# Scan scaling loads issued by GpSimd, first weights in two parts, two end tiles combined on VectorE

**Trace summary.** How to read it: one execution, slowest core, us unless ns; L and a number is a source line. 1 busy time by engine, 2 the same in 40 slices (tenths; PEclk the granted TensorE clock), 3 DMA queues, 4 the chain that set the end, 5 groups by cost and what they waited for, 6 DMA issues and landing times.

```text
span 1874.8 us, 28117 instructions
## 1 busy us (share of the span) xinstructions
PE 1782.6 (95%) x8558; PEld 1436.3 (77%) x8558; DVE 1044.2 (56%) x1292; ACT 868.6 (46%) x1123; POOL 232.6 (12%) x330
## 2 busy tenths in 40 slices
PE   7999999999999999679999969989999999999996
PEld 5888888888887777467887847768888888888862
DVE  3114555541111344552454665369999999999945
ACT  3232332321123555312232231168888888888844
POOL 0111121211110000000000003112121111111100
PEclk9999999999999999889999989999999999999998
DMA  6242323331234323574323352669999999999838
GB/s 242 98 123 102 121 76 120 120 118 62 95 125 145 110 91 130 191 254 155 113 90 107 99 180 79 214 243 425 393 387 385 392 390 386 389 389 383 319 131 312
DMA packets 116667, 388.33 MB, mean 207 GB/s; under 512 B 23809, under 2 KB 31233, under 8 KB 92034
## 3 DMA queue, kind: packets, MB, share of 16 engines
q1 hardware_dynamic: 92754, 323.65, 46.7%
q0 software_dynamic: 23856, 63.93, 9.3%
HBM read 335.21 MB, written 69.14 MB: 216 GB/s over the span
## 4 chain that ended last, share of the span: by engine, by line
PE 84%; DVE 6%; DMA 6%; issue 2%; ACT 2%; SPq 1%; DVEq 0%; ACTq 0%; POOLq 0%
PE ps L874 44%; PE ps L1165 19%; PE ps L1188 9%; PE ps L1033 2%; PE ps L968 2%; PE ps L1121 2%; PE ps L995 1%; PE ps L1046 1%; PE ps L1139 1%; DMA a_n<-arena 1%; PE ps L1175 1%; DMA arena<-in_w_in 1%; PE ps L984 1%; DVE wgt_l L1605 1%; DMA arena<-y_n 1%
## 5 line engine op out<-in xcount | busy, mean ns | idle before, releaser
L874 PE MATMUL ps<-act_h,wgt_h 128*128 128x512 f32 x768 | 306.9, 400 | 37.9 <-DVE arena L1767 24.4
L1253 ACT ACTIVATE act_h<-arena 128x1024 fp32r (+2 forms) x292 | 293.3, 1014 | 90.7 <-PE ps L1188 38.4
L1989 DVE TENSOR_TENSOR act_l<-arena,act_h 128x1024 fp32r<-128x1024 f32 x256 | 307.3, 1221 | 15.2 <-ACT act_h L1253 7.6
L874 PE MATMUL ps<-act_l,wgt_h 128*128 128x512 f32 x768 | 302.8, 394 | 0.0
L874 PE MATMUL ps<-act_h,wgt_l 128*128 128x512 f32 x768 | 302.5, 394 | 0.0
L1253 ACT ACTIVATE arena<-ps 128x512 f32<-128x512 f32 (+5 forms) x245 | 143.3, 603 | 333.4 <-PE ps L874 264.3
L1253 ACT ACTIVATE wgt_h<-arena 128x1024 fp32r (+3 forms) x220 | 222.1, 1034 | 93.8 <-PE ps L874 39.0
L1605 DVE TENSOR_TENSOR wgt_l<-arena,wgt_h 128x1024 fp32r<-128x1024 f32 (+2 forms) x92 | 102.4, 1144 | 292.3 <-ACT wgt_h L1253 288.1
L874 PE MATMUL ps<-wgt_h,act_h 128*128 128x512 f32 (+1 forms) x640 | 250.2, 391 | 4.5 <-DVE wgt_l L1605 4.5
L1253 ACT ACTIVATE arena<-arena 128x512 f32<-128x512 f32 (+4 forms) x131 | 75.0, 585 | 368.8 <-DVE arena L1647 121.3
L874 PE MATMUL ps<-wgt_h,act_l 128*128 128x512 f32 (+1 forms) x640 | 244.1, 381 | 0.0
(11 more groups left out here) (178 smaller groups left out, 2480.7 us busy)
## 6 DMA issues: line engine op xcount, KB each, us to landing
arena<-in_expert_w_gate SPq DMA_DIRECT2D x64, 1024.0 KB, 9.5
arena<-in_expert_w_up SPq DMA_DIRECT2D x64, 1024.0 KB, 9.8
arena<-in_expert_w_down SPq DMA_DIRECT2D x64, 1024.0 KB, 8.8
arena<-in_w_in SPq DMA_DIRECT2D x13, 2048.0 KB, 9.5
z_t<-arena POOLq DMA_DIRECT2D x56, 256.0 KB, 2.3
arena<-z_t SPq DMA_DIRECT2D x40, 256.0 KB, 3.2
arena<-y_n SPq DMA_DIRECT2D x16, 512.0 KB, 7.7
kv_n<-arena POOLq DMA_DIRECT2D x24, 256.0 KB, 2.2
```

The lines of the kernel that those rows point to most:

```text
L874: ins = pe.matmul(out, left(x, k), right(y, k), start=k == 0 and (x, y) == (0, 0), stop=k == KC - 1 and x == 1)
L1253: return act.activation(out, in_, f, **kw)
L1989: dve.tensor_tensor(dst[:, w * c:w * (c + 1), :], arrived(src, m, b, slice(w * c, w * (c + 1))), f(high[:, w * c:w * (c + 1), :]), ALU.sub ...
```

**Old kernel.**

| what | value |
|---|---|
| median of 3 runs | 1875.2 us (1872.19 to 1878.42) |
| the profiled execution, and its span | 1876.47 us, 1874.8 us |
| TensorE busy | 1782.6 us, 95% |
| VectorE, ScalarE, GpSimd busy | 56%, 46%, 12% |
| first pass of weights starts | 23.77 us |
| last store of a scaled scan tile lands | 852.28 us |
| TensorE clock in 780 to 800 and 820 to 840 us | 0.67 and 0.77 of full |
| last store of expert rows lands | 1826.60 us |
| DMA share in 1840 to 1860 us | 1.01 |

**Computes.**

```python
def reference(x, p, ...):
    z = x @ w_in[i]
    gq, gk, gv, glr, gr, sq, sk, sv, ga, gb = ...        # slices of z
    a = gla_mixer(gq, gk, gv, glr, gr, ...)              # scan; o * rsqrt(mean(o^2)) * norm_g * silu(gr)
    b = swa_mixer(sq, sk, sv, swa_sinks[i], rel_table)
    gate_a = jax.nn.sigmoid(ga + branch_gate_b[i, 0])
    gate_b = jax.nn.sigmoid(gb + branch_gate_b[i, 1])
    merged = gate_a * (a @ w_branch_gla[i]) + gate_b * (b @ w_branch_swa[i])
    x1 = layer_norm(DEEPNORM_ALPHA * x + merged @ w_out[i], ln1_g[i], ln1_b[i])
    y = hier_moe(x1, ...)                                # each token: two weighted expert rows
    ple = (p[i] @ w_ple[i]) * jax.nn.sigmoid(x1 @ w_ple_gate[i] + ple_gate_b[i])
    x = layer_norm(DEEPNORM_ALPHA * x1 + y + ple, ln2_g[i], ln2_b[i])
```

**Change tried.** At the start the first weight slice comes in two loads, after the second and the fourth token tile; the first slice's passes go by halves of the tokens, and the last four token tiles are transposed between its passes. Behind the scan, GpSimd issues the loads of the tiles to be scaled (`fin_o`, `fin_r`) beside their stores; SyncE issues the gates without them, the second branch slice is loaded during the scan, four of the eight late operand pieces are split between passes, and each tile is scaled one gating later. At the end all tiles of the residual are loaded before the last expert rows are stored, and the expert rows of tiles 6 and 7 are weighted and added by VectorE and normalised after tile 0.

```diff
+        SUMMED = NT - 2
+        ORDER = (0, NT - 2, NT - 1) + tuple(range(1, SUMMED))
+        ya = (zn, zo)
...
             for t in range(NT):
                 sp.dma_start(x_nat[t], tile(x, t)).then_inc(x_ld[t], 16)
-            load_slice(0, cols(w_in, C_SQ))
+                if t == 1:
+                    sp.dma_start(raw[:, 0, 0:KC // 2, :], w_first[:, 0:KC // 2, :]).then_inc(ln_ld, 16)
+                if t == NT // 2 - 1:
+                    sp.dma_start(raw[:, 0, KC // 2:KC, :], w_first[:, KC // 2:KC, :]).then_inc(w_loaded, 16)
...
                 if t == NT - 2:
                     for q in range(7, 10):
                         load_b(q)
+                    load_slice(S_WS + 1, cols(a["w_branch_swa"][0], SL))
                 if t == NT - 1:
                     for q in range(10, 12):
                         load_b(q)
+                    sp.wait_ge(gu_mm, 2 * NT)
+                    for i, h, c, j, m in list(half_order())[0:2]:
+                        load_gate(KC, 0, i, h, c, j, m)
                 gla_store(t)
...
-            for i, h, c, j, m in half_order():
-                load_gate(KC, 0, i, h, c, j, m)
-                if (i, h, c) == (0, 0, 1):
-                    sp.dma_start(ng_bc, bcast(a["gla_norm_g"], D)).then_inc(gu_ld, 16)
-                    sp.wait_ge(go_st, 16 * (NT + 1))
...
-                    for t in range(2):
-                        load_fin(t)
-                    load_slice(S_WS + 1, cols(a["w_branch_swa"][0], SL))
-                    for q in range(12, 2 * KC):
-                        load_b(q)
-                elif i == 0 and 4 * h + c > 1:
-                    load_fin(4 * h + c)
+            for q in range(12, 2 * KC):
+                load_b(q)
+            sp.wait_ge(go_st, 16 * (NT + 1))
+            sp.dma_start(ng_bc, bcast(a["gla_norm_g"], D)).then_inc(gu_ld, 16)
+
+            for n, (i, h, c, j, m) in enumerate(half_order()):
+                if n > 1:
+                    load_gate(KC, 0, i, h, c, j, m)
...
+            for t in range(2):
+                pool.dma_start(fin_r[t], r_d[t * P:(t + 1) * P, :]).then_inc(o_ld[t], 16)
+            pool.wait_ge(go_st, 16 * (NT + 1))
+            for t in range(2):
+                pool.dma_start(fin_o[t], o_d[t * P:(t + 1) * P, :]).then_inc(o_ld[t], 16)
             for t in range(NT):
-                pool.wait_ge(a_ok[t % 2], t // 2 + 1)
-                pool.dma_start(a_d[t * P:(t + 1) * P, :], fin_o[t % 2]).then_inc(a_st[t % 2], 16)
+                j = t % 2
+                pool.wait_ge(a_ok[j], t // 2 + 1)
+                pool.dma_start(a_d[t * P:(t + 1) * P, :], fin_o[j]).then_inc(a_st[j], 16)
+                if t + 2 < NT:
+                    pool.dma_start(fin_r[j], r_d[(t + 2) * P:(t + 3) * P, :]).then_inc(o_ld[j], 16)
+                    pool.wait_ge(a_st[j], 16 * (t // 2 + 1))
+                    pool.dma_start(fin_o[j], o_d[(t + 2) * P:(t + 3) * P, :]).then_inc(o_ld[j], 16)
...
+            def transpose_x(t):
                 pe.wait_ge(x_ld[t], 16)
                 transposes(x_nat[t], t, 2 * t + 1)
-
-
-            pe.wait_ge(tp_lo, TL_X)
-            with pe.Fori(0, NS) as i:
-                slice_channels(i + S_SQ, i * CPS + B_SQ)
+            for t in range(NT // 2):
+                transpose_x(t)
+
+            def later_x(h, c):
+
+                if h == 0 and c < 2:
+                    for t in range(2):
+                        transpose_x(NT // 2 + 2 * c + t)
+            slice_halves(S_SQ, B_SQ, whole=(4 + NT, TL_X), after=later_x)
+            slice_channels(S_SQ + 1, B_SQ + CPS)
...
-            for q in range(KC, 2 * KC):
+            for q in range(KC, KC + 4):
                 b_low(q)
...
                 gated(mT[:, i * CPS + c, h * SL:(h + 1) * SL], 0, B_WS, j, m)
-                if i == 0:
-                    finish_a(4 * h + c)
+                if (i, h) == (0, 0) and c < 2:
+                    for q in range(2 * c + 12, 2 * c + 14):
+                        b_low(q)
+                if i == 0 and 4 * h + c:
+                    finish_a(4 * h + c - 1)
+                if i == 0 and 4 * h + c == NT - 1:
+                    finish_a(NT - 1)
...
-            for t in range(HELD):
+            for t in range(NT):
                 load_z(t)
...
+            for t in ORDER[0:HELD + 2]:
+                if t < HELD:
+                    load_y(t, (y0[t], y1[t]), f_z[t])
+                else:
+                    load_y(t, ya[t - SUMMED], f_a[t - SUMMED])
...
+            def rows_combined(t):
+                dve.wait_ge(f_a[t - SUMMED], F_A + 32)
+                if t == SUMMED:
+                    dve.wait_ge(z_ld, 16 * HELD)
+                for c in range(2):
+                    dve.scalar_tensor_tensor(zt[t], ya[t - SUMMED][c], slot_w[:, c, t:t + 1], zt[t], ALU.mult, ALU.add,
+                                             **({"accum_out": f_sum[:, t:t + 1]} if c else {})
+                                             ).then_inc(f_add if c else dve_own, 1)
...
+            for t in range(SUMMED, NT):
+                rows_combined(t)
+            for n, t in enumerate(ORDER):
+                if HELD <= t < SUMMED:
+                    rows_added(t)
+                if n:
+                    normed(n - 1)
+            normed(NT - 1)
```

More of the change, by code:

```diff
@@ L310, in build @@
         b_ld, m_ok = sems("x_b_ld", 4), sem("merged_ok")
-        x_ld = b_ld + n_loaded + o_ld
+        x_ld = b_ld + n_loaded + gt_ld
         xp_ld = sems("x_piece_ld", 2)
@@ L330, in build @@
                              "y_done", "y_evacuated", "slots_y_stored"))
+        f_a = gt_ld
+        F_A = 16 * (2 * KC + 1)
         l2_ld, z_ld, f_z = sem("ln2_ld"), sem("z2_ld"), sems("y_ld", NT // 2)
@@ L401, in _ @@
             sp.dma_start(cst[:, :], a["cst"]).then_inc(cst_ld, 16)
+            w_first = cols(w_in, C_SQ)
             for t in range(NT):
                 sp.dma_start(x_nat[t], tile(x, t)).then_inc(x_ld[t], 16)
-            load_slice(0, cols(w_in, C_SQ))
+                if t == 1:
+                    sp.dma_start(raw[:, 0, 0:KC // 2, :], w_first[:, 0:KC // 2, :]).then_inc(ln_ld, 16)
+                if t == NT // 2 - 1:
+                    sp.dma_start(raw[:, 0, KC // 2:KC, :], w_first[:, KC // 2:KC, :]).then_inc(w_loaded, 16)
             load_slice(1, cols(w_in, C_SQ + SL))
@@ L469, in load_a, with load_gate @@
                 sp.dma_start(nat[t % 2], tile(a_d, t)).then_inc(n_loaded[t % 2], 16)
+            def load_gate(base, seq, i, h, c, j, m):
+                if seq + m:
+                    sp.wait_ge(gt_free[j], seq + m)
+                sp.dma_start(gld[j], z_d[Z_GATE + base + i * CPS + c, :, h * SL:(h + 1) * SL]).then_inc(gt_ld[j], 16)
             def gla_next(t):
@@ L495, in _ @@
                         load_b(q)
+                    sp.wait_ge(gu_mm, 2 * NT)
+                    for i, h, c, j, m in list(half_order())[0:2]:
+                        load_gate(KC, 0, i, h, c, j, m)
                 gla_store(t)
[L498 to L509, removed]
-            for i, h, c, j, m in half_order():
-                load_gate(KC, 0, i, h, c, j, m)
-                if (i, h, c) == (0, 0, 1):
-                    sp.dma_start(ng_bc, bcast(a["gla_norm_g"], D)).then_inc(gu_ld, 16)
-                    sp.wait_ge(go_st, 16 * (NT + 1))
-                    for b in range(2):
-                        sp.wait_ge(ev_stored[b], 16 * (E_END + NT))
-                    for t in range(2):
-                        load_fin(t)
-                    load_slice(S_WS + 1, cols(a["w_branch_swa"][0], SL))
-                    for q in range(12, 2 * KC):
-                        load_b(q)
-                elif i == 0 and 4 * h + c > 1:
-                    load_fin(4 * h + c)
+            for q in range(12, 2 * KC):
[5 more added lines that the diff above has]
+                    load_gate(KC, 0, i, h, c, j, m)
                 if (i, h, c) == (1, 0, 1):
@@ L673, in load_z @@
                 sp.dma_start(zt[t], z2_d[t * P:(t + 1) * P, :]).then_inc(z_held[t] if t < HELD else z_ld, 16)
-            for t in range(HELD):
+            for t in range(NT):
                 load_z(t)
-                if t == 1:
+                if t == HELD:
                     sp.dma_start(l2g, bcast(a["ln2_g"], D)).then_inc(l2_ld, 16)
@@ L680, in _, with load_y @@
             sp.sem_inc(t_sp, 1)
[L682 to L695, removed]
+            def load_y(t, pair, done):
+                for c in range(2):
+                    sp.dma_start(pair[c], y_d[c * SEQ + t * P:c * SEQ + (t + 1) * P, :]).then_inc(done, 16)
+            for t in ORDER[0:HELD + 2]:
[4 more added lines that the diff above has]
+            for n, t in enumerate(ORDER):
+                if n + HELD < SUMMED:
+                    sp.wait_ge(f_pe, n + 1)
+                    load_y(n + HELD, (y0[n], y1[n]), f_z[n])
+                sp.wait_ge(f_o[n % 2], n // 2 + 1)
```

(118 more changed lines are left out.)

**Effect.** The edit saved 0.95% of the run time.

The changed kernel takes 1856.14 us (median of 4 runs, 1855.46 to 1857.94) against 1873.99 us before (median of 4, one run more than in the table ahead): ratio 0.9905, 95% interval [0.9887, 0.9923]. It is 18 us faster; the forecast was 34 us.

The account below looks back on a forecast made before the run. TensorE, busy for 95% of the span, was taken to set the time, so only its waits could be won: 5 us at the start, 26 behind the scan and 3 at the end, 34 in all, giving 1841 us, range 1831 to 1853.

Parts of the forecast that it names:

- store 2.87, load about 4, VectorE 3.3 and issue near 0.6 make about 11 us for two tiles: Scaling loop behind the scan: one turn of store, load, scaling and issue serves two tiles in about 11 us.
- The forecast behind the scan: TensorE's waits for gating and weight low parts behind the scan: 26 of 30.1 us won, the loop ending near 826.
- four turns and the weight split: Scaling loop behind the scan: four turns of about 11 us from about 780 us, weight split among them, end near 826.
- A reading behind it: Behind the scan: TensorE waits 24.4 us for gating because gate tiles queue behind scaling loads that wait for stores.
- A further wait that the forecast counted too lightly: Behind the scan: TensorE's 5.7 us wait for weight low parts, counted within the 30.1 us of which 26 are won.
- The start: First weight passes: they begin some 8.5 us earlier, less four transposes moved between passes; 5 us won.
- The four transposes between passes: At the start: four token tile transposes of 0.88 us each move between passes, taking back part of the earlier start.
- The end: VectorE's stretch from 1843.39 us: two additions of 1.22 us and a little idle time leave it; 3 us won.
- The rival: Scaling loop: GpSimd's in-order service loses buffer overlap, 133 us instead of 62, ending about 1912 us; chance of slower 0.03.

**Why the prediction was right in direction and wrong in size.**

The forecast was 1841 us, 34 us gained: 5 at the start, 26 behind the scan, 3 at the end. The measured time is 1856.14 us against 1873.99, ratio 0.9905 [0.9887, 0.9923].

**Main cause of the gain.** Behind the scan 14.1 us were won, nearly all because the scaling of the scan's tiles starts earlier: 15.3 us behind the scan's last matmul instead of 27.3 us. The scaling itself, from its first multiplication to the landing of the last store, went only from 62.3 to 60.1 us. What let it start earlier is the order of the loads: before, 2 MB of weights and the first tiles to be scaled stood ahead of the operand pieces for which the first gating (the multiplication of a pass's result by its gate) waited. With that weight load alone moved into the scan, the kernel before took 1870.2 us against 1875.38, ratio 0.9973 [0.9961, 0.9985]; the first scaling came 5.5 us sooner and the stretch from the scan's last matmul to the pass behind the last store shrank by 4.4 us. With everything changed but the loads issued by SyncE again, that stretch kept 11.6 of its 14.1 us, and the first scaling started 17.0 us behind the scan. GpSimd's issuing, which gives the change its name, is worth the other 2.5 us by these traces; the median of that run lay 4.7 us higher (1860.88 us), with overlapping intervals. Splitting operand pieces between passes is worth nothing that one run can show: put back ahead of the gating, the stretch took 75.7 us against 76.3. About 5 of the 12 us of earlier start belong to the rest of the reordering together (late pieces and gates issued ahead of the tiles, scaling one gating later), which was not taken apart.

**The step that failed: "store 2.87, load about 4, VectorE 3.3 and issue near 0.6 make about 11 us for two tiles".** The forecast behind the scan had two parts: a start 10 us earlier (780 us instead of 790), and a loop of 46 us instead of 62. The start came 12.0 us earlier behind the scan, so that part held; the loop took 60.1 us. Of its terms the store was mis-sized. The forecast took the shortest of the stores that the trace before showed (2.87 to 7.95 us) for all of them. On the chain of the changed kernel lie five stores of 4.05 to 7.84 us, 28.6 us in all, where four of 2.87 make 11.5. The trace before could have told: the median of its eight stores was 6.7 us, and with it four turns and the weight split come to about 61 us. The scaling was as forecast (3.3 us each). The loads' sum was met by luck: three took 15.3 us, 5.1 each, where four of 4 were forecast. The chain holds a fifth store in place of the fourth load because GpSimd serves the tiles in order: the store of tile 1 was issued after that of tile 0 had landed, 1.5 us after its tile was ready.

**A reading behind it.** The forecast put TensorE's 24.4 us of waiting for gating down to gate tiles that wait behind stores. The longest of the three waits, 16.4 us, was for the first gating at 789.41 us, before any scaled tile was stored (793.61 us). It belonged to the late operand pieces, which landed at 786.16 us, and went with the earlier start.

That the stores between scaling and load hold the loop is shown by taking them off it. With the scaled tile written into another buffer, the same bytes moving and neither the next load nor the second slice's gatings waiting for a store, the kernel took 1840.7 us (one run, where the changed kernel's four lie between 1855.46 and 1857.94). TensorE's waits there fell from 19.6 to 5.6 us, and the stretch from 76.3 to 62.1 us. So some 14 us hung on two waits: that of a load for the store from the same buffer, and that of the gating for the last store. The stores themselves were all still made.

**Why the stores were long stays open.** They did not become longer by the change: the median from issue to landing was 6.7 us before and 5.9 us after. The DMA engines were busy for 0.80 of those 60 us. With SyncE issuing the loads the four stores on the chain made 16.2 us in place of 28.6, but the chain then passed through gate tiles loaded behind the scan's tiles, and the loop took 61.0 us against 60.1 us with GpSimd. The Trainium skill (Trainium Kernel Development and Optimization, section Key Constraints) says that transfers issued from SyncE, ScalarE and GpSimd run on the same 16 DMA engines and interleave, so that issuing from several saves issue time alone; these two loop times agree. Leaving the gate values' loads out (3.1 of 16.2 MB) shortened the loop to 55.3 us, with stores of 4.05 to 7.95 us on its chain, so the bytes beside the store are a part of its length but not the whole. Nor is a load issued right behind a store enough to lengthen it: in the run with another buffer, two stores with two loads issued 0.5 and 1.0 us behind them took 2.9 us each. In that trace the long stores (4.4 to 7.0 us) are three that were issued while two loads of 2.8 to 3.8 us earlier were still on their way. No run changes that alone.

**A further wait that the forecast counted too lightly.** VectorE writes the low parts of the next weights behind the scaling of tile 5, and that scaling waits for its load. So TensorE's wait for weights went from 5.7 to 11.1 us while its wait for gating fell from 24.4 to 8.5. It is the same loop, felt in another place.

**The start** was forecast at 5 us and brought 3.7. The passes begin 6.5 us earlier instead of 8.5; the transposes of two tiles on the chain ahead of them took 3.69 us, later pairs 1.75 us, which is about the difference. The four transposes between passes cost 3.5 us, as forecast, and the passes themselves took 0.7 us less.

**The end** was forecast at 3 us and cost 2.1. The stretch of normalisations did get 3.1 us shorter (28.4 to 25.3 us from its first to its last instruction), as forecast. But the last store of expert rows, on which everything there waits, took 8.03 us instead of 4.64, and the first normalisation came another 1.3 us later after it. The store is longer because 2 MB of residual are loaded beside it: with these loads put back behind it, it took 4.72 us. The time stayed at 1857.9 us all the same: VectorE then waited 4.4 us for output stores, against 2.1. The forecast had asked what the earlier loads save and not what they lie beside.

**Uncounted.** About 2.9 us were won between the scan's stretch and the last expert, around a load of `w_out` weights, which no step of the forecast named.

**The rival** that was named, that GpSimd's in-order service would lose the overlap of the two buffers, did not come: the loop took 60.1 us and not 133. In-order service shows once, as the store issued 1.5 us after its tile was ready. The time given for it, 1912 us, was also summed wrongly: 1841 us already counts a loop of 46 us, so a loop of 133 us would have made about 1928.

**What to carry to other kernels.**

In a loop that loads a tile, works on it in place and stores it from the same buffer, count the store at its usual length in the trace and not at its shortest, and look first whether the result can go to a buffer of its own: that was worth 15 us here (one run), and the choice of the issuing engine 2.5 by the traces. When a load is moved earlier, look at which store or load on the chain it will lie beside: at the end here a store became 3.4 us longer by the loads issued ahead of it. Read a gain by landmarks on the chain: "the loop is shorter" and "the loop starts earlier" give the same wait and ask for different next steps.

**What the runs showed that was not expected.**

A store of 512 KB took anything from 2.9 to 8.5 us in the kernel before, and the engine that issues the loads does not settle its length: with SyncE the median of the eight was 6.7 us in the kernel before and 3.2 us in the changed kernel with the loads given back to it, with GpSimd it was 5.9 us. Taking 19% of the bytes away left stores of 4.05 to 7.95 us on the chain. At the end, too, moving 2 MB of loads changed one store by 3.3 us (8.03 to 4.72) and the kernel's time by nothing that could be measured.
